# Hybrid encoder step on 8 cores: the prefix state by way of the mixed tokens (weighted keys times turned tokens, then value weights), with the band's norm done early

## The chip, the cores and the metric

One Trainium2 chip, one program on 8 of its cores, each core on its own 128 rows of the prompt. The metric is the device time of the slowest core in microseconds (us). The engines of a core are named as in the profile: PE is TensorE, DVE is VectorE, ACT is ScalarE, POOL is GpSimd, SP is SyncE, which issues the DMAs.

## What is computed

A two-layer encoder: gated linear attention (GLA), a feed-forward layer, banded attention, a feed-forward layer. The change touches one thing, the state with which GLA starts on a core. For each of 4 heads it is a sum over the 384 tokens ahead of the core's band:

```python
z = rmsnorm(x) @ w_in                       # k: 4 heads x 128, v: 4 heads x 256, a: 16
la = log_sigmoid(a @ w_gate2 + b_gate) / 16 # per head and key feature
b = cumsum(la, axis=tokens)
state = einsum('tk,tv->kv', k * exp(b_last - b), v)
```

With W the value weights of a head, v = xn @ W, so the same state is (weighted k)^T xn, taken first, times W. D_MODEL is 1024. Everything is float32. The large products are made from two rounded parts of each operand (hi and lo) in three matmuls: hi by hi, lo by hi, hi by lo.

## The kernel before

Each core runs five stages on the same engines: `prefix` (the state above), `gla` (656 tokens: 512 past, 16 sample, 128 own, called the band), a feed-forward tail, attention, a second tail. Tokens lie features by tokens, as [128, 8 chunks of features, tokens].

Weights come in units of 128 x 1024 elements, in the order of PREFIX_UNITS and the other lists. SP fetches a unit into one of 4 raw slots, ACT rounds it to w_hi (L256, called as `more()`), POOL subtracts to get w_lo (L263), and PE waits for that. A slot of w_hi and w_lo is free when the last bank that used its unit is filled. Each engine's instructions are written out in one order, which follows the list `fills`: a key of that list is one PSUM bank that PE fills. There are 8 banks in a ring.

The keys of the prefix are "pa" (the gate's rank-16 product, 24 matmuls of 384 columns), "pre_sum" (sum of squares), "pr" (its transposes), "pl" h (the gate of head h, from w_gate2), "pk" h (keys of head h, 24 matmuls of 384 columns), "pv" h,i (values of head h and tile i of 128 tokens, 24 matmuls of 256 columns), "pt" h,i (transpose of the weighted keys), and "ps" h (the state, L531, from p_klt and p_v). For each head ACT makes t1 and t2 from "pl" (Identity, Abs, Exp, Ln, L574 to L578), DVE the running sum and the difference to its end (`log_decay`, L626 to L633), ACT the decay (Exp, L594), and DVE weighs the keys (L651, L656).

The norm of the band is made inside the prefix by `Norm`: ACT squares 16 chunks (`square`, L353), PE sums them over features (`sums`, L361), ACT takes the root (L367), DVE the inverse (L374) and the scaled tokens (`scale`, L380), ACT rounds them into a_hi (L386) and POOL makes a_lo (`lower`, L391). GLA's first product, key ("a", 1), waits for a_lo chunk by chunk and for its own weight unit.

## Time and profile before

| what | us |
|---|---|
| median of 3 runs (1237.23 to 1351.19) | 1238.57 |
| the profiled execution, device time | 1236.08 |
| its slowest core, span in the trace | 1234.2 |
| the eight cores' spans | 1228.9 to 1234.2 |
| PE busy (97% of the span) | 1195.9 |
| DVE busy (47%) | 578.8 |
| ACT busy (37%) | 457.4 |
| POOL busy (26%) | 326.9 |

Times in the trace are counted from the start of the span. "Idle before" is what an engine waited ahead of an instruction, with what released it. Matmuls overlap: the time of one is longer than the step from one to the next, so the steps between starts are what is to be read.
### The profile page before, as it was taken

The page shows a single profiled execution, that of the slowest core. Times are in us where ns is not written, and L with a number is a line of the kernel's source. Part 1 is how long each engine was busy: PE and PEld are TensorE (multiplying, and loading weights), DVE is VectorE, ACT ScalarE, POOL GpSimd, SP SyncE. Part 2 cuts the span into 40 slices and gives each one's busy share as a digit, 9 for nine tenths or more (in the row PEclk, how much of TensorE's full clock was granted, in tenths as well). Part 3 has the DMA queues.
Part 4 walks back from the last instruction along what each step waited for, and adds up shares of the span by engine and source line. Part 5 has one row for each costly group of instructions (what it writes and reads, how often), then busy time and mean ns, then how long its engine had stood idle before and what let it go on. Part 6 is the DMA issues. An engine that isn't in the chain of part 4 may idle for free.

```text
span 1234.2 us, 20607 instructions; the slowest of 8 cores (1228.9 to 1234.2 us)
## 1 busy us (share of the span) xinstructions
PE 1195.9 (97%) x8411; PEld 1150.7 (93%) x8411; DVE 578.8 (47%) x1047; ACT 457.4 (37%) x836; POOL 326.9 (26%) x154
## 2 busy tenths in 40 slices
PE   6998999999999999999999999999999999899997
PEld 5978999898989999999999999999999997599997
DVE  3382135253527995657447744676722005332213
ACT  5874454534424652333223322344411224520001
POOL 4545303131302125423533251334433200000000
PEclk9999999999999999999999999999999999899999
DMA  8513212121106123323424332244522029578882
GB/s 253 156 33 102 70 35 69 36 65 39 35 35 201 35 99 130 112 89 131 145 81 145 106 129 98 86 133 147 151 86 69 1 102 316 211 225 272 270 270 75
DMA packets 44347, 149.35 MB, mean 121 GB/s; under 512 B 4896, under 2 KB 7712, under 8 KB 43968
## 3 DMA queue, kind: packets, MB, share of 16 engines
q1 hardware_dynamic: 44256, 148.05, 37.1%
q8 instruction: 68, 1.11, 0.4%
q14 instruction: 23, 0.19, 0.0%
HBM read 139.69 MB, written 10.31 MB: 122 GB/s over the span
## 4 chain that ended last, share of the span: by engine, by line
PE 89%; DVE 6%; ACT 3%; issue 1%; POOL 0%; DMA 0%; SPq 0%; DVEq 0%; ACTq 0%
PE ps L330 22%; PE ps L331 22%; PE ps L332 22%; PE ps L417 12%; PE ps L819 1%; PE ps L815 1%; PE ps L2003 1%; PE ps L803 1%; PE ps L2040 1%; PE ps L2054 1%; PE ps L2016 1%; DVE b_lo L1500 1%; PE ps L361 1%; DVE p_sq L380 1%; DVE acc L1421 1%
## 5 line engine op out<-in xcount | busy, mean ns | idle before, releaser
L263 POOL TENSOR_TENSOR w_lo<-w_raw,w_hi 128x1024 fp32r<-128x1024 f32 x116 | 281.9, 2434 | 653.1 <-ACT w_hi L256 653.0
L330 PE MATMUL ps<-a_hi,w_hi 128*128 128x328 f32 x840 | 266.7, 318 | 0.5 <-DVE w_lo L224 0.5
L331 PE MATMUL ps<-a_hi,w_lo 128*128 128x328 f32 x840 | 263.6, 314 | 0.0
L332 PE MATMUL ps<-a_lo,w_hi 128*128 128x328 f32 x840 | 262.8, 313 | 0.0
L330 PE MATMUL ps<-b_hi,w_hi 128*128 128x328 f32 (+1 forms) x608 | 194.6, 320 | 12.7 <-DVE b_lo L615 9.8
L331 PE MATMUL ps<-b_hi,w_lo 128*128 128x328 f32 (+1 forms) x608 | 193.2, 318 | 0.0
L332 PE MATMUL ps<-b_lo,w_hi 128*128 128x328 f32 (+1 forms) x608 | 192.2, 316 | 0.0
L256 ACT CAST w_hi<-w_raw 128x1024 fp32r<-128x1024 f32 x116 | 120.9, 1047 | 147.5 <-PE ps L332 127.8
L330 PEld LDWEIGHTS ps<-a_hi,w_hi 128*128 128x128 f32 x840 | 158.7, 189 | 4.6 <-issue 3.0
L331 PEld LDWEIGHTS ps<-a_hi,w_lo 128*128 128x128 f32 x840 | 158.6, 189 | 0.7
L332 PEld LDWEIGHTS ps<-a_lo,w_hi 128*128 128x128 f32 x840 | 158.5, 189 | 0.0
L330 PEld LDWEIGHTS ps<-b_hi,w_hi 128*128 128x128 f32 x608 | 115.7, 190 | 15.0 <-POOL w_lo L263 9.5
L331 PEld LDWEIGHTS ps<-b_hi,w_lo 128*128 128x128 f32 x608 | 115.9, 191 | 0.1
L332 PEld LDWEIGHTS ps<-b_lo,w_hi 128*128 128x128 f32 x608 | 116.0, 191 | 0.0
L330 PE MATMUL ps<-w_hi,a_hi 128*128 128x256 f32 x384 | 109.1, 284 | 0.0
L332 PE MATMUL ps<-w_lo,a_hi 128*128 128x256 f32 x384 | 107.9, 281 | 0.0
L331 PE MATMUL ps<-w_hi,a_lo 128*128 128x256 f32 x384 | 107.7, 281 | 0.0
L219 ACT CAST w_hi<-w_raw 128x512 fp32r<-128x512 f32 x77 | 46.5, 619 | 92.7 <-PE ps L332 32.5
L1470 DVE TENSOR_TENSOR res<-res,ps 128x328 f32<-128x328 f32 x80 | 39.4, 493 | 76.9 <-PE ps L332 76.8
L330 PEld LDWEIGHTS ps<-w_hi,a_hi 128*128 128x128 f32 x384 | 72.3, 188 | 0.9 <-issue 0.9
L332 PEld LDWEIGHTS ps<-w_lo,a_hi 128*128 128x128 f32 x384 | 72.3, 188 | 0.0
L331 PEld LDWEIGHTS ps<-w_hi,a_lo 128*128 128x128 f32 x384 | 72.3, 188 | 0.0
(238 smaller groups left out, 1878.9 us busy)
## 6 DMA issues: line engine op xcount, KB each, us to landing
w_raw<-in_weights SPq DMA_DIRECT2D x166, 512.0 KB, 4.7
w_late<-in_weights SPq DMA_DIRECT2D x56, 512.0 KB, 5.1
bias_row<-in_bias_own SPq DMA_DIRECT2D x16, 320.0 KB, 3.9
masked_bias<-bias_row SPq DMA_DIRECT2D x16, 320.0 KB, 2.3
k_bias<-masked_bias SPq DMA_DIRECT2D x13, 320.0 KB, 9.6
res<-in_x_band SPq DMA_DIRECT2D x1, 2624.0 KB, 13.6
res<-in_x_band SPq DMA_DIRECT2D x4, 656.0 KB, 10.0
res<-in_x_prefix SPq DMA_DIRECT2D x4, 384.0 KB, 7.1
```

The costliest lines, as they stand in the source:

```text
L219: act.copy(self.op_views(g, i)[0], self.block(g, name)).then_inc(self.op_rounded, 1)
L256: act.copy(self.halves(at, 2)[0], self.raw[:, u % RAW_RING, :]).then_inc(self.rounded, 1)
L263: pool.tensor_tensor(lo, self.raw[:, u % RAW_RING, :], f32(hi), ALU.subtract).then_inc(self.lowered, 1)
L330: pe.matmul(out, w_hi, x_hi, start=first, stop=False)
L331: pe.matmul(out, w_lo, x_hi, start=False, stop=False)
L332: return pe.matmul(out, w_hi, x_lo, start=False, stop=last)
L361: m = pe.matmul(bank[:, :HALF], self.c.ones, self.c.sq[:, i, :], start=k == 0, stop=k == DK - 1)
L380: dve.scalar_tensor_tensor(self.c.tmp[:, i, :], self.c.res[:, k, cols], self.c.gains[:, gain, k:k + 1], self.c.rms[:, cols], ALU.mult, ALU ...
L417: m = pe.matmul(out, w[:, k * P:(k + 1) * P], x[:, k, cols], start=k == 0, stop=k == count - 1)
L803: pe.matmul(out[:, :GDV], klt[r, i % 2, :], v[r, h % 2, i, :]).then_inc(c.banks.filled, 1)
L815: pe.matmul(out[:, j * P:j * P + n], v[:n, h % 2, i, f], sc[:n, 2 if i == SAMPLE else i % 2, :n], start=True, stop=False)
L1470: c.banks.done(dve.tensor_tensor(c.res[:, d, HALVES[n]], c.res[:, d, HALVES[n]], bank[:, :HALF], ALU.add), key)
```

## The change

The values of the prefix are not made any more. The 384 prefix tokens, as they were loaded, are transposed by PE ("px", 6 banks of 4 transposes of 128 x 128) and split by ACT and DVE into x_hi and x_lo, which lie in the memory of a_hi and a_lo. The keys of all four heads come first. Their weighted forms are transposed in one bank for each head ("pt" h), and split into p_klt_hi and p_klt_lo. Then "pg" pair,f multiplies 128 features f of the turned tokens with the weighted keys of two heads (3 token tiles by 3 products, 256 columns, 16 banks); ACT and DVE split the result, with the norm's gain, into g_hi and g_lo, in the memory of b_hi and b_lo. "ps" h is then `rows` on g and the value units (24 matmuls of 256 columns for each head). The factor 1/rms is squared into the weights of the keys, since it belongs to key and value.

The weight units come in the order a, the 4 key units, the 8 value units, then GLA's. The constants are fetched two units earlier, and the load of the band also waits for the last "px". The 16 squares, the sums and the roots of the band's norm stand between the keys, its 16 scalings beside the first eight "pg", and its 16 roundings and 16 subtractions all behind the last "pg", since a_hi and a_lo hold the turned tokens up to there. The subtractions move from POOL to DVE.

The diff, without what only renames:

```diff
@@ -77,8 +77,7 @@
-PREFIX_UNITS = [("a", 0), ("v", 0, 0), ("v", 0, 1), ("v", 1, 0), ("v", 1, 1), ("k", 0), ("v", 2, 0), ("v", 2, 1),
-                ("k", 1), ("k", 2), ("v", 3, 0), ("v", 3, 1), ("k", 3)]
+PREFIX_UNITS = [("a", 0)] + [("k", _h) for _h in range(GH)] + [("v", _h, _j) for _h in range(GH) for _j in range(2)]
...
@@ -352,26 +351,24 @@
-    def sums(self, pe):
-        for part, key in enumerate(self.keys):
-            bank = self.c.banks.open(pe, key)
...
-    def root(self, act):
-        for part, key in enumerate(self.keys):
...
-    def invert(self, dve):
-        for part, key in enumerate(self.keys):
...
+    def sums(self, pe, part):
+        bank = self.c.banks.open(pe, self.keys[part])
...
+    def root(self, act, part):
+        key = self.keys[part]
...
+    def invert(self, dve, part):
+        self.c.banks.taken(dve, self.keys[part])
...
-    def lower(self, pool, hi, lo):
+    def lower(self, dve, hi, lo):
...
-            pool.wait_ge(self.rounded, i + 1)
-            pool.tensor_tensor(lo[:, k, cols], self.c.tmp[:, i, :], f32(hi[:, k, cols]), ALU.subtract
-                               ).then_inc(self.lowered, 1)
+            dve.wait_ge(self.rounded, i + 1)
+            dve.tensor_tensor(lo[:, k, cols], self.c.tmp[:, i, :], f32(hi[:, k, cols]), ALU.subtract
+                              ).then_inc(self.lowered, 1)
...
@@ -439,43 +436,53 @@
-    fills = [("pa",), ("pre_sum",), ("pv", 0, 0), ("pv", 0, 1), ("pv", 0, 2)] + [("pr", i) for i in range(NT)]
-    fills += [("pl", 0)] + values(1) + [("pk", 0), ("pl", 1), ("pv", 2, 0)] + turns(0) + [("pv", 2, 1), ("ps", 0)]
-    fills += [("pv", 2, 2), ("pk", 1)] + [("mix_norm", "sum", n) for n in range(2)] + [("pl", 2)] + turns(1)
-    fills += [("pk", 2), ("ps", 1), ("pl", 3), ("pv", 3, 0)] + turns(2) + [("pv", 3, 1), ("ps", 2), ("pk", 3)]
-    fills += [("pv", 3, 2)] + turns(3) + [("ps", 3)]
-    c.banks.plan(fills)
+
+    def mixes(pair, some):
+        return [("pg", pair, f) for f in some]
+
+    sums = [("mix_norm", "sum", n) for n in range(2)]
+    turns = [("px", i, j) for i in range(NT) for j in range(2)]
+    fills = [("pa",), ("pre_sum",)] + turns + [("pk", 0), ("pl", 0), ("pl", 1), ("pk", 1), ("pl", 2), ("pk", 2), ("pl", 3)]
+    fills += [("pt", 0), ("pk", 3), ("pt", 1), sums[0], ("pt", 2), sums[1], ("pt", 3)]
+    fills += mixes(0, range(DK)) + mixes(1, [0]) + [("ps", 0)] + mixes(1, range(1, 4)) + [("ps", 1)]
+    fills += mixes(1, range(4, DK)) + [("ps", 2), ("ps", 3)]
+    early = fills[:fills.index(("pl", 1))]
+    c.banks.plan(early, {("pk", 0): ("pre_sum",)})
+    c.banks.ring += 1
+    c.banks.plan(fills[len(early):])
     c.w.last_fill[U["a", 0]] = ("pa",)
     for h in range(GH):
-        c.w.last_fill.update({U["v", h, 0]: ("pv", h, NT - 1), U["v", h, 1]: ("pv", h, NT - 1), U["k", h]: ("pk", h)})
-    SQUARE_AT = values(1) + turns(0) + values(2)[:2]
-
-    SCALE_AT = {("mix_norm", "sum", 0): range(0, 4), ("ps", 1): range(4, 10), ("pl", 3): range(10, 2 * DK)}
-    ROUND_AT = {("pv", 3, 0): range(0, 4), ("pt", 2, NT - 1): range(4, 8), ("pv", 3, 1): range(8, 12),
-                ("pk", 3): range(12, 2 * DK)}
+        c.w.last_fill.update({U["v", h, 0]: ("ps", h), U["v", h, 1]: ("ps", h), U["k", h]: ("pk", h)})
+
+    MORE_AT = {("pa",): 1, sums[0]: 1, ("pg", 1, 1): 1, ("pg", 1, 2): 1, ("pg", 1, 4): 1, ("pg", 1, 5): 1, ("ps", 3): 2}
+    MORE_AT.update({("pk", h): 1 for h in range(GH)})
+    SQUARE_AT = {("pl", 2): 3, ("pk", 2): 3, ("pl", 3): 3, ("pt", 0): 3, ("pk", 3): 4}
+    SCALE_AT = {("pg", 0, f): range(2 * f, 2 * f + 2) for f in range(DK)}
+    DECAY_AT = {("pl", 1): 0, ("pl", 2): 1, ("pl", 3): 2, ("pt", 0): 3}
...
-    a_t, rms, rms_rows = place("p_a", [RANK, PRE]), place("p_rms", [P, PRE]), place("p_rms_rows", [P, NT])
-    root = place("p_root", [P, PRE])
-    t1, t2, b, dif, kl, total = (place(f"p_{n}", [P, PRE]) for n in ("t1", "t2", "b", "dif", "kl", "total"))
-    v, klt = place("p_v", [P, 2, NT, GDV]), place("p_klt", [P, NT, P])
+    t1, t2, b, kl, total = (place(f"p_{n}", [P, PRE]) for n in ("t1", "t2", "b", "kl", "total"))
+    dif = [place("p_dif", [P, PRE]), c.rms[:, :PRE]]
+    rms, root = c.acc[:, :PRE], total
+    klt_hi, klt_lo = (place(f"p_klt_{n}", [P, NT, NQK], F32R) for n in ("hi", "lo"))
     sq = c.sq.rearrange("p i t -> p (i t)")[:, :4 * PRE].rearrange("p (i t) -> p i t", t=PRE)
+    x_hi, x_lo = (t.rearrange("p k t -> p (k t)")[:, :NT * D].rearrange("p (i d) -> p i d", d=D)
+                  for t in (c.a_hi, c.a_lo))
+    g_hi, g_lo = c.b_hi[:, :, :NQK], c.b_lo[:, :, :NQK]
...
@@ -484,16 +491,16 @@
         for i in range(DK // 2):
             k = slice(2 * i, 2 * i + 2)
             sp.dma_start(c.res[:, k, :PRE], a["x_prefix"][:, k, :]).then_inc(x_in[i], 16)
-        for u in range(1, RAW_RING):
-            c.w.fetch(sp, u)
+        c.w.fetch(sp, 1)
         sp.dma_start(c.consts, a["consts"]).then_inc(const_in, 16)
         sp.dma_start(c.w_gate2, a["w_gate2"]).then_inc(const_in, 16)
-        for u in range(RAW_RING, RAW_RING + 3):
+        for u in range(2, RAW_RING + 1):
             c.w.fetch(sp, u)
         sp.wait_ge(lowered, DK)
         sp.wait_ge(squared, DK)
+        c.banks.full(sp, turns[-1])
         sp.dma_start(c.res, a["x_band"]).then_inc(band_in, 16)
-        for u in range(RAW_RING + 3, STARTS[1] + RAW_RING):
+        for u in range(RAW_RING + 1, STARTS[1] + RAW_RING):
             c.w.fetch(sp, u)
...
@@ -507,31 +514,42 @@
+            elif kind == "px":
+                i, j = key[1:]
+                for k in range(4 * j, 4 * j + 4):
+                    m = pe.transpose(out[:, (k - 4 * j) * P:(k - 4 * j + 1) * P], c.res[:, k, i * P:(i + 1) * P], c.ident)
+                m.then_inc(c.banks.filled, 1)
...
-            elif kind == "pv":
-                rows(pe, c, U["v", key[1], 0], key, c.b_hi, c.b_lo, key[2] * P)
...
+            elif kind == "pg":
+                pair, f = key[1:]
+                for h in (2 * pair, 2 * pair + 1):
+                    c.banks.taken(pe, ("pt", h))
+                for turn in turns:
+                    c.banks.taken(pe, turn)
+                out = c.banks.open(pe, key)[:, :MIXED]
+                w, x = slice(f * P, (f + 1) * P), slice(pair * MIXED, (pair + 1) * MIXED)
+                for i in range(NT):
+                    m = product(pe, out, x_hi[:, i, w], x_lo[:, i, w], klt_hi[:, i, x], klt_lo[:, i, x],
+                                i == 0, i == NT - 1)
+                m.then_inc(c.banks.filled, 1)
             elif kind == "ps":
-                out, h = c.banks.open(pe, key), key[1]
-                for i in range(NT):
...
-                    m = pe.matmul(out[:, :GDV], klt[:, i, :], v[:, h % 2, i, :], start=i == 0, stop=i == NT - 1)
-                m.then_inc(c.banks.filled, 1)
+                h = key[1]
+                c.banks.taken(pe, ("pg", h // 2, DK - 1))
+                rows(pe, c, U["v", h, 0], key, g_hi, g_lo, h * P)
...
@@ -576,36 +594,32 @@
-            elif kind == "pv":
-                h, i = key[1:]
-                if i == 0:
-                    more()
...
-                c.banks.done(act.activation(v[:, h % 2, i, :], bank[:, :GDV], ACT.Copy, scale=rms_rows[:, i:i + 1]), key)
-                if i == NT - 1:
-                    more()
-                    if h == GH - 1:
-                        more()
+                act.copy(klt_hi[:, :, heads(h)], bank[:, :PRE].rearrange("p (i t) -> p i t", t=P)
+                         ).then_inc(klt_rounded, 1)
+            elif kind == "pg":
...
+                act.activation(g_hi[:, f, pair * MIXED:(pair + 1) * MIXED], bank[:, :MIXED], ACT.Copy,
+                               scale=c.gains[:, G_MIX0, f:f + 1]).then_inc(g_rounded, 1)
+            elif kind == "mix_norm":
+                if key[2] == 0:
+                    c.banks.taken(act, ("pk", GH - 1))
+                band.root(act, key[2])
+            if key in DECAY_AT:
+                h = DECAY_AT[key]
+                act.wait_ge(acc, 3 * h + 3)
+                act.activation(dif[h % 2], dif[h % 2], ACT.Exp, scale=-1.0 / TAU).then_inc(decay, 1)
-                for _ in range(2):
+                for _ in range(SQUARE_AT[key]):
                     band.square(act, squares[0])
                     squares[0] += 1
-            band.round(act, c.a_hi, ROUND_AT.get(key, ()))
+            if key == ("pg", 1, DK - 1):
+                band.round(act, c.a_hi, range(2 * DK))
+        more()
...
@@ -628,9 +642,18 @@
+            if h >= 2:
+                c.banks.taken(dve, ("pk", h - 2))
+            dve.tensor_scalar(dif[h % 2], b, b[:, PRE - 1:], None, ALU.subtract).then_inc(acc, 1)
+
+        def weigh(h):
+            dve.wait_ge(decay, h + 1)
+            dve.tensor_tensor(dif[h % 2], dif[h % 2], rms, ALU.mult).then_inc(scaled, 1)
+            dve.wait_ge(scaled, h + 1)
+            bank = c.banks.full(dve, ("pk", h))
             if h:
-                c.banks.taken(dve, ("pk", h - 1))
-            dve.tensor_scalar(dif, b, b[:, PRE - 1:], None, ALU.subtract).then_inc(acc, 1)
+                c.banks.full(dve, ("pt", h - 1))
+            c.banks.done(dve.tensor_tensor(kl, bank[:, :PRE], dif[h % 2], ALU.mult), ("pk", h))
...
             kind = key[0]
...
+                dve.tensor_tensor(rms, rms, rms, ALU.mult).then_inc(inverse, 1)
...
+                c.banks.done(dve.tensor_tensor(x_lo[:, i, cols], bank, f32(x_hi[:, i, cols]), ALU.subtract), key)
...
+                if key[1]:
+                    weigh(key[1] - 1)
+                if key[1] == GH - 1:
+                    weigh(GH - 1)
...
+                c.banks.done(dve.tensor_tensor(klt_lo[:, :, heads(h)], bank[:, :PRE].rearrange("p (i t) -> p i t", t=P),
+                                               f32(klt_hi[:, :, heads(h)]), ALU.subtract), key)
+            elif kind == "pg":
...
+                c.banks.done(dve.scalar_tensor_tensor(g_lo[:, f, cols], bank[:, :MIXED], c.gains[:, G_MIX0, f:f + 1],
+                                                      f32(g_hi[:, f, cols]), ALU.mult, ALU.subtract), key)
...
+            if key == ("pg", 1, DK - 1):
+                band.lower(dve, c.a_hi, c.a_lo)
...
-        for u in range(STARTS[1] + 1):
-            c.w.lower(pool, u)
-        band.lower(pool, c.a_hi, c.a_lo)
-        for u in range(STARTS[1] + 1, STARTS[1] + AHEAD):
+        for u in range(STARTS[1] + AHEAD):
             c.w.lower(pool, u)
```

## Rows read from the trace of the kernel before

**Rows 1.** The page: the chain that ended last, its shares by engine.

```profile
PE 89%; DVE 6%; ACT 3%; issue 1%; POOL 0%; DMA 0%; SPq 0%; DVEq 0%; ACTq 0%
```

**Rows 2.** Busy us by stretch: PE, PEld, DVE, ACT, POOL, clock, DMA share, GB/s.

```profile
96.50:97.00 0.50, 0.50 (x3) 0.45 (x3) 0.00 (x0) 0.49 (x1) 0.50 (x1) 0.79 0.00 0
...
98.00:99.00 1.00, 1.00 (x6) 1.00 (x5) 0.77 (x3) 0.00 (x0) 1.00 (x3) 0.50 0.14 16
...
100.00:100.50 0.50, 0.50 (x4) 0.50 (x4) 0.00 (x0) 0.00 (x0) 0.50 (x1) 0.79 1.18 377
```

**Rows 3.** PE in order of time: start, us, instruction, idle before it; first half.

```profile
17.68 0.91 PE L509 MATMUL ps<-p_total,consts 128*128 128x384 f32 x2 [0.65 <-DMA w_gate<-in_w_gate]
...
28.49 0.49 PE L513 MATMUL ps<-consts,p_root 128*128 128x128 f32 x3
28.91 0.91 PE L517 MATMUL ps<-p_a,w_gate 16*128 16x384 f32 x2
29.74 0.39 PE L330 MATMUL ps<-w_hi,b_hi 128*128 128x256 f32 x1
...
38.37 0.34 PE L330 MATMUL ps<-b_hi,w_hi 128*128 128x384 f32 x1
...
42.68 0.91 PE L517 MATMUL ps<-p_a,w_gate 16*128 16x384 f32 x2
```

**Rows 4.** PE in order of time, behind the keys: norm sums, states, GLA's start.

```profile
57.98 8.99 PE L361 MATMUL ps<-p_sq,consts 128*128 128x328 f32 x32
...
83.88 1.53 PE L531 MATMUL ps<-p_v,p_klt 128*128 128x256 f32 x6 [1.84 <-issue]
...
94.58 0.55 PE L525 MATMUL ps<-consts,p_kl 128*128 128x128 f32 x3 [2.12 <-DVE p_kl L656]
95.80 1.95 PE L531 MATMUL ps<-p_v,p_klt 128*128 128x256 f32 x6 [0.68 <-issue]
97.19 0.83 PE L330 MATMUL ps<-a_hi,w_hi 128*128 128x328 f32 x1
...
106.73 0.79 PE L778 MATMUL ps<-g_a,w_gate 16*128 16x328 f32 x2 [0.56 <-issue]
```

**Rows 5.** ACT in order of time, from the gate of head 0.

```profile
31.08 0.60 ACT L574 ACTIVATE p_t<-ps,small 128x384 f32<-128x384 f32 x1
...
32.31 1.28 ACT L577 ACT_TABLE_LOAD   x1
33.61 0.53 ACT L577 ACTIVATE p_t<-p_t 128x384 f32<-128x384 f32 x1
...
35.45 0.53 ACT L578 ACTIVATE p_t<-p_t 128x384 f32<-128x384 f32 x1
35.88 1.04 ACT L256 CAST w_hi<-w_raw 128x1024 fp32r<-128x1024 f32 x1
...
37.19 0.83 ACT L353 ACTIVATE p_sq<-res 128x328 f32<-128x328 f32 x2
```

**Rows 6.** DVE in order of time: decay sums, the norm's scaling.

```profile
36.01 0.56 DVE L626 SCALAR_TENSOR_TENSOR p_t<-p_t 128x384 f32<-128x384 f32 x1 [6.83 <-ACT p_t L578]
36.60 0.96 DVE L628 TENSOR_TENSOR_SCAN p_b<-consts,p_t 128x384 f32<-128x384 f32 x1
...
78.80 2.91 DVE L380 SCALAR_TENSOR_TENSOR p_sq<-res,small,rms 128x328 f32<-128x328 f32 x6
...
86.03 6.75 DVE L380 SCALAR_TENSOR_TENSOR p_sq<-res,small,rms 128x328 f32<-128x328 f32 x6
```

**Rows 7.** Groups by line and shape up to 110 us: busy us, mean ns.

```profile
L263 POOL TENSOR_TENSOR w_lo<-w_raw,w_hi 128x1024 fp32r<-128x1024 f32 x18 | 44.1, 2468 | 51.3 <-ACT w_hi L256 51.3
...
L374 DVE RECIPROCAL rms<-rms 128x328 f32<-128x328 f32 x2 | 4.4, 2204 | 4.2 <-ACT rms L367 4.2
```

**Rows 8.** POOL in order of time: the band's subtractions.

```profile
84.35 16.23 POOL L391 TENSOR_TENSOR a_lo<-p_sq,a_hi 128x328 fp32r<-128x328 f32 x16
```

More of the change, by code:

```diff
@@ L353, in square @@
         act.activation(self.c.sq[:, i, :], self.c.res[:, k, cols], ACT.Square).then_inc(self.squared, 1)
[L355 to L374 removed]
+    def sums(self, pe, part):
+        bank = self.c.banks.open(pe, self.keys[part])
+        for k in range(DK):
+            i = part * DK + k
+            pe.wait_ge(self.squared, i + 1)
+            m = pe.matmul(bank[:, :HALF], self.c.ones, self.c.sq[:, i, :], start=k == 0, stop=k == DK - 1)
+        m.then_inc(self.c.banks.filled, 1)
+    def root(self, act, part):
+        key = self.keys[part]
+        bank = self.c.banks.full(act, key)
+        self.c.banks.done(act.activation(self.c.rms[:, self.parts[part]], bank[:, :HALF], ACT.Sqrt, bias=self.c.eps,
+                                         scale=1.0 / D), key)
+    def invert(self, dve, part):
+        self.c.banks.taken(dve, self.keys[part])
+        rms = self.c.rms[:, self.parts[part]]
+        dve.reciprocal(rms, rms).then_inc(self.inverse, 1)
     def scale(self, dve, gain, some):
@@ L516, in _ @@
                 out, h = c.banks.open(pe, key), key[1]
-                pe.matmul(out[:, :PRE], c.w_gate2[:, h * P:(h + 1) * P], a_t).then_inc(c.banks.filled, 1)
-            elif kind == "pv":
-                rows(pe, c, U["v", key[1], 0], key, c.b_hi, c.b_lo, key[2] * P)
+                pe.matmul(out[:, :PRE], c.w_gate2[:, heads(h)], a_t).then_inc(c.banks.filled, 1)
             elif kind == "pk":
@@ L557, in _ @@
             more()
-        mine = [x for x in fills if x != ("pv", 2, 0)]
-        mine.insert(mine.index(("pv", 2, 1)), ("pv", 2, 0))
-        for key in mine:
+        for key in fills:
             kind = key[0]
-            if kind in ("pa", "pk") and key != ("pk", GH - 1):
+            for _ in range(MORE_AT.get(key, 0)):
                 more()
@@ L578, in _ @@
                 act.activation(t2, t2, ACT.Ln, bias=1.0).then_inc(soft, 1)
-            elif kind == "pv":
-                h, i = key[1:]
-                if i == 0:
-                    more()
+            elif kind == "pt":
+                h = key[1]
                 bank = c.banks.full(act, key)
-                c.banks.taken(act, ("pr", i))
-                if h >= 2:
-                    c.banks.full(act, ("ps", h - 2))
-                c.banks.done(act.activation(v[:, h % 2, i, :], bank[:, :GDV], ACT.Copy, scale=rms_rows[:, i:i + 1]), key)
-                if i == NT - 1:
-                    more()
-                    if h == GH - 1:
-                        more()
-            elif kind == "pk":
-                act.wait_ge(acc, 3 * key[1] + 3)
-                act.activation(dif, dif, ACT.Exp, scale=-1.0 / TAU).then_inc(decay, 1)
-            elif kind == "pt":
-                h, i = key[1:]
-                bank = c.banks.full(act, key)
-                if h:
-                    c.banks.full(act, ("ps", h - 1))
-                c.banks.done(act.copy(klt[:, i, :], bank[:, :P]), key)
-            elif kind == "mix_norm" and key[2] == 0:
-                band.root(act)
```

67 lines of the change are left out of this document (31 added, 36 removed).

## The prediction

> **What bounds the kernel now.** I read the page first. PE is the chain that ended last for 89% of the span, DVE 6%, ACT 3% [rows 1]. So the time is PE's work, plus the places where PE waits or runs slowly. The change touches only the prefix, which ends where GLA's first product starts, at 97.19 us [rows 4]. The question is when that start comes afterwards, and how long that product takes. Next I read PE in order of time. Nearly all steps are back to back. The exceptions are small: 0.65 us for the constants ahead of the sum of squares [rows 3], and 1.84, 2.12 and 0.68 us around the last two states [rows 4]. Behind the last ones PE runs at half clock: the granted clock is 0.79 over the half microsecond from 96.5, 0.50 at 98 to 99, 0.79 over the half microsecond from 100.0 [rows 2]. That is about 3.4 us at 1.2 in place of 2.4 GHz, 1.7 us lost, after more than 2 us in which PE hardly worked. With smaller gaps at the first weights there are some 8 us of waits and 1.7 us of slow clock that a better order could win.
>
> **PE's work.** Three value tiles take from 29.74 to 38.37, 2.88 us each, so 0.12 us for a matmul of 256 columns; a key product takes from 38.37 to 42.68, 4.3 us; a gate product about 0.85 us; the three transposes from 28.49 to 28.91, 0.14 us each [rows 3]. A state takes 1.3 us (83.88, with the keys behind it) [rows 4]. Removed: 12 value tiles 34.5, 4 states 5.2, the "pr" transposes 0.4, together 40.1 us. Added: 24 transposes 3.4, 16 "pg" of 9 matmuls 17.3, 4 "ps" of 24 matmuls 11.5, together 32.2 us. Keys, gates, the 12 transposes of weighted keys and the norm's sums (8.99 us at 57.98 [rows 4]) stay. PE's work falls by 7.9 us.
>
> **What must now hide the decays.** Before, the values were the work that PE did while ACT and DVE made the decays. Now only the keys (17 us) stand there, so I walk the other engines through the new order.
>
> PE ends the sum of squares at about 18 (the constants come two units earlier, and 17.68 was a wait of 0.65 for them [rows 3]); 3.4 for "px", 4.3 for the first key and 0.85 for the gate of head 0 bring it to 26.4. ACT takes 4.9 us for a gate with both table loads (31.08 to 35.98), and 3.6 where the Exp table is already in; a decay is a load and an Exp, 1.85 us; a weight unit about 1.0; a square 0.37, two starting 37.19 and taking 0.83 [rows 5]. ACT may start on head 1 only when DVE has made the running sum of head 0, 0.6 + 1.0 us after ACT's Ln [rows 6]. So from 26.4: head 0 4.9, the wait 1.6, head 1 4.9, decay 1.85, heads 2 and 3 with a decay each 2 x 5.45, the last decay 0.55; that is 51.1. In between stand 16 squares (5.9), four weight units (4.0) and two copies of turned keys (0.9, my estimate from the squares): 61.9. The Sqrt table and the first root, 1.85, end at 63.7.
>
> PE meanwhile is through three keys and four gates at 37.6 and waits for the weighted keys of head 0. Those come after decay 0 (39.7) and two DVE operations of 0.56: 40.8, a wait of 3 us. It waits again for head 1 (47.2), then for the squares. None of this matters yet, since ACT is late anyway.
>
> DVE then makes two inverses of 2.2 us each [rows 7] and two halves of the turned keys, 0.5 each, since its order sets them between: 69.1. Now it takes the first eight "pg". After each it scales two chunks of the band, at 2.91 / 6 = 0.48 us [rows 6]. The eighth "pg" lies behind 14 of them: 14 x 0.48 + 8 x 0.4 (0.56 for 384 columns [rows 6], so about 0.4 for 256) = 9.9 us, 79.0. PE has had the eight and a ninth filled by about 71. **"ps" 0 needs the eighth split in two, so PE stands for some 8 us.** That is the largest wait, and before had none like it.
>
> **The tail.** From 79.0: "ps" 0 2.9, three "pg" 3.2, "ps" 1 2.9, four "pg" 4.3: 92.3. The value units are free of this: each is rounded when a "ps" frees its slot, and POOL's 2.47 us [rows 7] fits under the "pg". PE then goes on with "ps" 2 and 3, after about 1 us for the last split, until 99.0. GLA's first product, however, needs its weight unit. ACT rounds that unit only behind 16 roundings of the band (16 x 0.37 = 5.9, by the squares of the same width): 92.3 + 0.45 + 5.9 + 1.0 + 2.45 on POOL = 102.1. PE waits 3.1 us more. DVE's 16 subtractions, about 0.5 each, run just behind ACT's roundings, and the product takes them chunk by chunk, so I cost them at nothing; without that cover they would be 8 us. POOL loses them (84.35, 16.23 us [rows 8]), which gains nothing, since POOL is not late in the new order.
>
> GLA's first product took from 97.19 to about 106.2, with 1.7 of slow clock in it, so 7.3 at full clock. 102.1 + 7.3 + 0.7 = 110.1 for the next product, against 106.73 [rows 4]: 3.4 us later. PE's own work, 7.9 us less, is more than eaten by waits. The clock is still to come. Bounds for a fall are 0 and, by the rows, 1.7 us [rows 2]. After 8 us of standing, and after 3 us where 2.12 and 0.68 were enough before, I take 1.7 both times: 6.8 us later. From there PE's queue is full, and the shift goes through to the end.
>
> The sum against its own execution: 1236.1 + 6.8 = 1242.9. The median of the runs lies 2.5 above that execution, so 1245.
>
> **A weighing.** On ACT the table load at 32.31 lasts 1.28, and the Exp starts at 33.61, so the load costs its 1.28 and 0.02 [rows 5]. The Trainium skill, "ScalarE: Activation LUTs", section "What ACT_TABLE_LOAD costs", adds a drain of about 1.38 us to each switch; by that the ten loads on the walk above would make it 13.8 us longer. The trace shows no such drain here.
>
> **Rivals.**
> - *The waits stay hidden, faster than before.* If ACT's walk is 9 us shorter than I make it, or the scalings don't hold the eighth "pg", the two big waits shrink to those of before and PE's saving is what remains: 1236.1 - 7.9 = 1228.2, by the median 1231. With all waits and the slow clock gone as well it is 1221. For it: the trace has PE at work 97% of the time with much the same decays. Against it: those had 34.5 us of values to hide under. It decides from the point where "ps" 0 can start before about 72.
> - *POOL slows the scalings.* One scaling takes 0.48, but six took 6.75, 1.13 each, when POOL was making a_lo at the same time [rows 6, 8]. If POOL were at work from 69 to 79 it would add 14 x 0.65 = 9 us: 1254 by the median. Against it: POOL's last unit ahead of this is rounded at about 62 and done by 65. The Trainium skill, "SBUF — State Buffer", section "SBUF: two separate sides", calls the port pair that DVE and GpSimd share an exclusive lock, held for a whole instruction. By that the trace agrees: 1.13 is 0.48 and most of a POOL instruction of 16.23 / 16 = 1.01.
> - *Every table load costs its drain.* Ten of them on the walk, 1.38 longer each as an estimate from that page: 1245 + 14 = 1259. One chance in 100, by the row at 33.61.
> - *The shift is taken up in GLA.* Then 1239. It would need waits of PE there that a later start uses up, and PE is busy 97% of the whole span already.
>
> **How the numbers follow.** The forecast with its own range (one clock fall or two, 2 us either way, 1241 to 1249) has 0.55; faster by the first rival 0.27, with a fifth of it below 1229; POOL 0.1; taken up in GLA 0.05; drains and anything larger 0.03. The range 1229 to 1254 leaves out about 0.1 to 0.15. Two per cent is 25 us, about what a measurement of this kernel can tell from no change. The first rival reaches it not even with every wait gone (17 us), and the second neither; so faster 0.01, within 0.97, slower 0.02.
>
> **What the profile will show.** Step by step: PE busy falls by about 8 us; PE idle some 3 us before the first "pt"; a long idle of 6 to 9 us before the first "ps", released by DVE; an idle of about 3 us before GLA's first product, released by POOL's w_lo; ACT nearly without idle from 26 to 64; the scalings at 0.48. GLA's first product starts near 102 at full clock, or 2 to 4 us later with the clock falls. I am wrong if "ps" 0 starts before 75, if the scalings take 1 us, or if the first product waits for a_lo in place of its weights.

## The result, and the profile after

The changed kernel takes 1245.1 us (median of 20 runs) against 1239.5 for the kernel before (20 runs). The ratio is 1.0048, with a 95% interval of 1.0024 to 1.0071. It is slower, by an amount well inside 2%: 5.9 us. The ratios of this document leave out executions in a slower state of the chip, 6 of the 20 before and 2 of the 20 now, without which the two medians are 1237.9 and 1244.9. The forecast was 1245, and the range 1229 to 1254. The profiled execution took 1242.64, with a slowest core of 1240.9 us against 1234.2 before.

The page of the changed kernel: span, busy times, and the engines' shares of the chain that ended last.

```profile
span 1240.9 us, 20575 instructions; the slowest of 8 cores (1235.0 to 1240.9 us)
...
PE 1191.4 (96%) x8360; PEld 1147.7 (92%) x8360; DVE 585.9 (47%) x1087; ACT 462.0 (37%) x838; POOL 310.6 (25%) x138
...
PE 86%; DVE 5%; ACT 5%; issue 2%; DMA 1%; SPq 0%; POOL 0%; DVEq 0%; ACTq 0%
```

PE works 4.5 us less than before and the span is 6.7 us longer. PE's share of the chain went from 89% [rows 1] to 86%, so PE is waited on less and waits more. PE in order of time shows which. These are, from 17 us on, the rows with a wait of more than 1 us ahead of them, and the starts of the stages (start, us, instruction, idle before it and its releaser).

```profile
17.70 2.78 PE L521 MATMUL ps<-consts,res 128*128 128x128 f32 x24
...
40.14 0.90 PE L533 MATMUL ps<-consts,p_kl 128*128 128x128 f32 x3 [3.44 <-DVE p_kl L656]
...
53.94 1.37 PE L359 MATMUL ps<-p_sq,consts 128*128 128x328 f32 x4 [2.96 <-ACT p_sq L352]
...
60.44 0.36 PE L329 MATMUL ps<-p_klt_hi,a_hi 128*128 128x256 f32 x1
...
77.03 0.58 PE L329 MATMUL ps<-w_hi,b_hi 128*128 128x256 f32 x1 [6.63 <-DVE b_lo L692]
...
94.19 0.39 PE L329 MATMUL ps<-w_hi,b_hi 128*128 128x256 f32 x1 [1.08 <-DVE b_lo L692]
...
103.58 0.64 PE L329 MATMUL ps<-a_hi,w_hi 128*128 128x328 f32 x1 [3.47 <-POOL w_lo L262]
...
113.16 0.79 PE L814 MATMUL ps<-g_a,w_gate 16*128 16x328 f32 x2 [0.56 <-issue]
...
116.91 0.81 PE L814 MATMUL ps<-g_a,w_gate 16*128 16x328 f32 x2
```

GLA's first product starts at 103.58, where it stood at 97.19, and the next product at 113.16, where it stood at 106.73 [rows 4]. The whole loss of 6.4 us has happened by then, and GLA gives nothing back. The two waits behind the keys are as forecast: 6.63 us for the eighth "pg", split late by DVE, and 3.47 us for the weight unit from POOL.

The busy times by stretch (PE, PEld, DVE, ACT, POOL, granted clock, DMA share, GB/s) show what each long wait drags behind it.

```profile
40.00:44.00 4.00, 3.86 (x13) 3.86 (x14) 0.78 (x3) 3.89 (x6) 2.20 (x1) 0.50 0.15 14
...
54.00:60.00 6.00, 5.97 (x23) 3.94 (x24) 2.89 (x6) 6.00 (x14) 2.36 (x1) 1.00 0.00 0
...
70.00:77.00 7.00, 0.40 (x4) 0.18 (x2) 7.00 (x17) 0.47 (x1) 0.00 (x0) 0.70 0.00 0
77.00:82.00 5.00, 4.97 (x23) 4.97 (x24) 1.31 (x3) 0.00 (x0) 0.00 (x0) 0.50 0.00 0
82.00:84.00 2.00, 2.00 (x15) 2.00 (x15) 0.42 (x1) 1.11 (x2) 0.25 (x1) 0.73 0.03 8
...
103.50:107.00 3.50, 3.42 (x12) 3.42 (x13) 0.06 (x1) 0.00 (x0) 3.50 (x3) 0.51 0.53 150
```

In these stretches PE works at half clock three times, each time just behind a wait of 3.4 us or more; behind the wait of 2.96 us, ahead of 53.94, the clock is 1.00. In the stretch 70 to 77 DVE is busy for all 7.00 us, PE and ACT for 0.40 and 0.47 and POOL not at all: it is DVE's queue that PE waits for.

The other engines in order of time in these stretches, POOL, ACT and DVE:

```profile
60.31 2.39 POOL L262 TENSOR_TENSOR w_lo<-w_raw,w_hi 128x1024 fp32r<-128x1024 f32 x1 [0.43 <-ACT w_hi L255]
...
100.51 10.04 POOL L262 TENSOR_TENSOR w_lo<-w_raw,w_hi 128x1024 fp32r<-128x1024 f32 x4 [5.71 <-ACT w_hi L255]
...
61.55 0.54 ACT L365 ACTIVATE rms<-ps,small 128x328 f32<-128x328 f32 x1
...
93.52 5.97 ACT L383 CAST a_hi<-p_sq 128x328 fp32r<-128x328 f32 x16
99.39 3.88 ACT L255 CAST w_hi<-w_raw 128x1024 fp32r<-128x1024 f32 x4
...
62.11 2.20 DVE L371 RECIPROCAL rms<-rms 128x328 f32<-128x328 f32 x1 [2.24 <-ACT rms L365]
...
67.55 1.02 DVE L377 SCALAR_TENSOR_TENSOR p_sq<-res,small,rms 128x328 f32<-128x328 f32 x2
...
94.06 7.26 DVE L388 TENSOR_TENSOR a_lo<-p_sq,a_hi 128x328 fp32r<-128x328 f32 x16
```

ACT's first root is at 61.55, behind a table load. DVE scales at 0.5 us a chunk, since POOL ended at 62.7 and starts again only at 83.8. The 16 roundings of the band (5.97 us) stand ahead of the weight unit on ACT, and the product waits for that unit's w_lo on POOL. DVE's 16 subtractions take 0.45 us each, and POOL is idle until the last two. The first of POOL's four units, begun at 100.51 beside those two, takes 3.02 us, where a unit alone takes 2.4.

### The profile page after: what moved, and what is told of

It reads as the page before. It is cut to its first block, busy times and chain, and to the rows that moved or that the text cites. A ratio compares the mean times of both kernels' runs of the same rounds, so it can differ in the third digit from the quotient of the medians.

```text
span 1240.9 us, 20575 instructions; the slowest of 8 cores (1235.0 to 1240.9 us)
## 1 busy us (share of the span) xinstructions
PE 1191.4 (96%) x8360; PEld 1147.7 (92%) x8360; DVE 585.9 (47%) x1087; ACT 462.0 (37%) x838; POOL 310.6 (25%) x138
## 4 chain that ended last, share of the span: by engine, by line
PE 86%; DVE 5%; ACT 5%; issue 2%; DMA 1%; SPq 0%; POOL 0%; DVEq 0%; ACTq 0%
PE ps L329 22%; PE ps L330 21%; PE ps L331 21%; PE ps L414 12%; PE ps L855 1%; PE ps L851 1%; PE ps L839 1%; PE ps L2090 1%; PE ps L2076 1%; DMA k_bias<-masked_bias 1%; PE ps L2039 1%; PE ps L2052 1%; DVE acc L1457 1%; DMA res<-in_x_prefix 1%; DVE a_lo L1463 1%
```

## The experiments

The theory: two places hold PE back, the 14 scalings ahead of the eighth "pg" on DVE, and the 16 roundings ahead of GLA's first unit on ACT; the clock falls follow from them. The rivals: the wait would only move, or the subtractions, now on DVE, would be late next. Ratios are to the kernel before. Each diff is against the changed kernel unless it says otherwise. DK is 8.

**1. The scalings later.** e1 moves all 16 behind the eighth "pg":

```diff
-    SCALE_AT = {("pg", 0, f): range(2 * f, 2 * f + 2) for f in range(DK)}
+    SCALE_AT = {("pg", 0, DK - 1): range(0, 4), ("pg", 1, 0): range(4, 8), ("pg", 1, 1): range(8, 10),
+                ("pg", 1, 2): range(10, 12), ("pg", 1, 3): range(12, 16)}
```

> One edit to the changed kernel: the 16 scalings of the band stand behind the eighth to twelfth pg in DVE's order, in place of two behind each of the first eight. My theory (DVE's scalings hold the split of the eighth pg, so PE stands 6.6 us ahead of the first ps, and its clock falls there): the first ps starts near 71 in place of 77.0, the wait is under 1.5 us, the clock stays at 1.00, and the time is 7 to 9 us shorter, about 1237. The wait of 3.5 us ahead of GLA's first product stays. Rival, that ACT's chain of decays bounds the prefix from start to end: the first ps moves by less than 2 us, or the wait comes back one for one ahead of the third ps, and the time stays within 2 us of 1245.

Measured: 1.0009 (0.9998 to 1.0020). About 5 us are won on the changed kernel, where 7 to 9 were expected. The first "ps" starts at 71.72 with no wait, so its wait was the scalings' doing. But a new wait came up at the third "ps". PE, DVE and POOL of this kernel in order of time:

```profile
71.72 0.39 PE L329 MATMUL ps<-w_hi,b_hi 128*128 128x256 f32 x1
...
90.84 0.58 PE L329 MATMUL ps<-w_hi,b_hi 128*128 128x256 f32 x1 [5.73 <-DVE b_lo L693]
...
99.77 0.42 PE L329 MATMUL ps<-a_hi,w_hi 128*128 128x328 f32 x1 [0.87 <-POOL w_lo L262]
...
71.58 1.96 DVE L377 SCALAR_TENSOR_TENSOR p_sq<-res,small,rms 128x328 f32<-128x328 f32 x4
...
76.84 4.59 DVE L377 SCALAR_TENSOR_TENSOR p_sq<-res,small,rms 128x328 f32<-128x328 f32 x2
...
76.06 5.01 POOL L262 TENSOR_TENSOR w_lo<-w_raw,w_hi 128x1024 fp32r<-128x1024 f32 x2 [13.36 <-ACT w_hi L255]
```

Four scalings take 1.96 us while POOL is idle, and two take 4.59 while POOL makes w_lo. All 16 take 15.3 us here, and 8.2 in the changed kernel. The move frees PE at one place and puts the scalings beside POOL, where they cost the wait again, a stage later. What is won is that GLA's product starts 3.8 us earlier than in the changed kernel, behind a wait of only 0.87, and so at full clock: the next product, at 107.77, is 5.4 us earlier. (Ahead of the norm's sums PE waits 3.70 us here, and the clock is at 0.50 from 55 to 58; as in the changed kernel ACT's chain is late there.)

**2. The unit first.** e2 lets ACT round GLA's first unit in the middle of the band's roundings, and so one unit fewer behind the last "ps":

```diff
-    MORE_AT = {("pa",): 1, sums[0]: 1, ("pg", 1, 1): 1, ("pg", 1, 2): 1, ("pg", 1, 4): 1, ("pg", 1, 5): 1, ("ps", 3): 2}
+    MORE_AT = {("pa",): 1, sums[0]: 1, ("pg", 1, 1): 1, ("pg", 1, 2): 1, ("pg", 1, 4): 1, ("pg", 1, 5): 1, ("ps", 3): 1}
...
-                band.round(act, c.a_hi, range(2 * DK))
+                band.round(act, c.a_hi, range(DK))
+                more()
+                band.round(act, c.a_hi, range(DK, 2 * DK))
```

> One edit to the changed kernel: ACT rounds GLA's first weight unit between the 8th and the 9th rounding of the band, in place of behind the 16th. My theory (the weight unit, late behind the roundings, holds GLA's first product): POOL has the unit ready near 101, where the last ps ends, the wait of 3.5 us ahead of the product goes to under 1 us and with it the fall of the clock, 3 to 5 us shorter, about 1241. The wait ahead of the first ps stays at 6.6. Rival, that a_lo is what is late: the product's wait stays, put down to DVE's subtractions, and the time does not change.

Measured: 1.0049 (1.0032 to 1.0066), so nothing won. The product starts at 99.05 in place of 103.58, and then waits for a_lo: the rival was right. The PE rows and DVE's 16 subtractions:

```profile
108.83 0.42 PE L329 MATMUL ps<-a_hi,w_hi 128*128 128x328 f32 x1 [1.86 <-DVE a_lo L388]
...
110.10 1.41 PE L816 MATMUL ps<-g_a,w_gate 16*128 16x328 f32 x2 [0.56 <-issue]
...
116.86 0.85 PE L816 MATMUL ps<-g_a,w_gate 16*128 16x328 f32 x2
...
92.11 3.97 DVE L388 TENSOR_TENSOR a_lo<-p_sq,a_hi 128x328 fp32r<-128x328 f32 x8
...
96.92 11.86 DVE L388 TENSOR_TENSOR a_lo<-p_sq,a_hi 128x328 fp32r<-128x328 f32 x8 [0.83 <-ACT a_hi L383]
```

Eight subtractions take 3.97 us with POOL idle and 11.86, 1.48 each, with POOL at work. The waits for a_lo are 0.63 and 1.86 us, and the next product, at 110.10, is still 3.1 us earlier than in the changed kernel. The rest goes to the clock, which falls behind these waits and is 0.50 over all of 112 to 116: from here to the second gate product PE takes 6.76 us (to 116.86), where the changed kernel takes 3.75 (113.16 to 116.91). There the two kernels are level. In the changed kernel the 16 roundings ahead of the unit are also what keeps POOL idle during the subtractions.

**3. Both.**

> Both edits together, the scalings late and the weight unit early. My theory: the two waits are separate and add, 10 to 13 us shorter than the changed kernel, about 1233, which is 5 us under the kernel before: PE's 7.9 us less work shows once the waits are gone. Rival, that one wait covers the other: no better than the better of the two alone, about 1237. Rival, that PE's saving is not real (the turned tokens cost what the values did): GLA's first product starts no earlier than before's 97.2.

Measured: 1.0045 (1.0030 to 1.0060). The expected sum of the two gains did not come. The product starts at 100.86 and waits 0.64 and 1.86 us for a_lo; the next product is at 112.35, and as in e2 the clock is at 0.50 over 112 to 116. Each edit takes a wait away by putting DVE's work beside POOL's.

**4. The subtractions back on POOL**, ahead of the unit, as in the kernel before:

```diff
-        for u in range(STARTS[1] + AHEAD):
+        for u in range(STARTS[1]):
+            c.w.lower(pool, u)
+        band.lower(pool, c.a_hi, c.a_lo)
+        for u in range(STARTS[1], STARTS[1] + AHEAD):
             c.w.lower(pool, u)
```

> One part of the change undone in the changed kernel: the band's 16 subtractions go back from DVE to POOL, ahead of GLA's first weight unit in POOL's order. At 1.01 us each POOL ends them near 94 + 16 = 110 and the unit near 112.5, so GLA's first product starts near 112.5 in place of 103.6: 9 us slower than the changed kernel, about 1254. If the move to DVE cost or gained nothing of its own (rival: the product takes the chunks as they come, and the unit is all that matters), within 2 us of 1245.

Measured: 1.0104 (1.0089 to 1.0119), some 7 us slower than the changed kernel, where 9 were expected. POOL's 16 subtractions take 13.52 us here, 0.85 each and not 1.01, with DVE nearly idle beside them. PE waits 10.49 us where it had waited 3.47:

```profile
110.70 0.64 PE L329 MATMUL ps<-a_hi,w_hi 128*128 128x328 f32 x1 [10.49 <-POOL w_lo L262]
```

So within the new order the move of the subtractions to DVE is worth 7 us.

**5. Half of the scalings later.** e5 leaves one scaling behind each of the first eight "pg" and puts two behind each of the next four:

```diff
-    SCALE_AT = {("pg", 0, f): range(2 * f, 2 * f + 2) for f in range(DK)}
+    SCALE_AT = {("pg", 0, f): range(f, f + 1) for f in range(DK)}
+    SCALE_AT.update({("pg", 1, f): range(8 + 2 * f, 10 + 2 * f) for f in range(4)})
```

> Between the changed kernel and the run with late scalings: one scaling behind each of the first eight pg, the other eight two by two behind the ninth to twelfth. If each scaling ahead of the eighth pg costs its 0.47 us one for one, the first ps starts 7 x 0.47 = 3.3 us earlier, near 73.7, the wait ahead of it is near 3.4 in place of 6.6. My theory after the run with late scalings (VectorE's scalings and POOL's weight units exclude each other): the six scalings behind the tenth to twelfth pg meet POOL's four units and take over 1 us each in place of 0.47, and ps 2 waits some 2 to 4 us in place of 1.1. Rival (it was only the number of scalings behind the ninth pg that was late): they take 0.47 and ps 2 waits 1.1.

Measured: 1.0034 (1.0018 to 1.0049). The first wait is half as long as in the changed kernel, and the two pairs of scalings that meet POOL take 4.24 and 4.87 us:

```profile
73.39 0.58 PE L329 MATMUL ps<-w_hi,b_hi 128*128 128x256 f32 x1 [3.44 <-DVE b_lo L693]
...
93.95 0.58 PE L329 MATMUL ps<-w_hi,b_hi 128*128 128x256 f32 x1 [4.45 <-DVE b_lo L693]
```

Seven scalings fewer ahead of the eighth "pg" made its wait 3.2 us shorter (6.63 to 3.44), 0.46 each, the price of one scaling. That settles the first wait in size. As in e1, a new wait stands ahead of the third "ps", 4.45 us. The clock is at 0.50 behind both, over 73.3 to 79 and 94 to 99, and only 1.7 us are won on the changed kernel.

**6. The scalings where POOL is idle.** e6 makes them in one block behind the ninth "pg", and ACT takes two units one "pg" later, so that POOL starts later:

```diff
-    MORE_AT = {("pa",): 1, sums[0]: 1, ("pg", 1, 1): 1, ("pg", 1, 2): 1, ("pg", 1, 4): 1, ("pg", 1, 5): 1, ("ps", 3): 2}
+    MORE_AT = {("pa",): 1, sums[0]: 1, ("pg", 1, 2): 1, ("pg", 1, 3): 1, ("pg", 1, 4): 1, ("pg", 1, 5): 1, ("ps", 3): 2}
-    SCALE_AT = {("pg", 0, f): range(2 * f, 2 * f + 2) for f in range(DK)}
+    SCALE_AT = {("pg", 0, DK - 1): range(0, 4), ("pg", 1, 0): range(4, 16)}
```

> The run with late scalings, with the two kept apart: 4 scalings behind the eighth pg and 12 behind the ninth, and the first two value units of the second half rounded one pg later each, so that POOL starts some 2 us later. My theory (the port is what made the late scalings slow): the first twelve take 0.47 each, the wait of 5.7 ahead of ps 2 goes to about 1, GLA's first product starts near 95 with the clock at 1.00, and the time is 3 to 5 us under the run with late scalings, about 1234, so 3 to 4 us under the kernel before. Rival (DVE's 7.7 us of scalings do not fit anywhere between the first and the third ps): the wait ahead of ps 2 stays over 4 us and the time within 1 us of 1238.

Measured: 1.0004 (0.9994 to 1.0014). PE, POOL and DVE in order of time:

```profile
98.73 0.64 PE L329 MATMUL ps<-a_hi,w_hi 128*128 128x328 f32 x1 [5.41 <-POOL w_lo L262]
...
93.73 11.96 POOL L262 TENSOR_TENSOR w_lo<-w_raw,w_hi 128x1024 fp32r<-128x1024 f32 x4 [3.35 <-ACT w_hi L255]
...
75.06 5.73 DVE L377 SCALAR_TENSOR_TENSOR p_sq<-res,small,rms 128x328 f32<-128x328 f32 x12
...
87.27 9.20 DVE L388 TENSOR_TENSOR a_lo<-p_sq,a_hi 128x328 fp32r<-128x328 f32 x16
```

The scalings cost 0.48 us again and both long waits at the states are gone. But 3 to 5 us under e1 were expected, and less than 1 came. The product, expected at 95, started at 98.73: POOL began its unit at 93.73, while DVE was subtracting, and ended it 4.95 us later, for what takes 2.4 alone; the other three of its four units take 7.0 us, 2.3 each. DVE meanwhile made its last seven or so subtractions without a hitch, up to 96.4, so POOL waited through several of them and not through one. The blocking works in both directions: at 88 it was the other way round, and one subtraction stood some 2.6 us behind POOL's unit before. So the 16 took 9.20 us, against 7.26. Behind its wait of 5.41 us PE works at half clock, and the next product comes only at 109.31.

**7. The same, with the unit behind the 12th rounding.** e7 is e6 with `range(12)`, `more()`, `range(12, 16)` in the edit of e2.

> The run before this one, and GLA's first weight unit rounded by ACT behind the 12th of the 16 roundings. Where the unit came behind the 8th, its product then waited for a_lo, since eight subtractions ran beside POOL at 1.48 us each. Behind the 12th only four can. My theory: GLA's first product starts 1.5 us earlier, near 93.5, its wait under 1 us, no wait for a_lo, and the time 1 to 2 us under the run before this one. Rival: the last four still collide and the second half of the product waits 1 to 3 us for a_lo, no gain.

Measured: 0.9999 (0.9988 to 1.0009). The product starts at 91.98, 11.6 us earlier than in the changed kernel, but it crawls behind the subtractions, and the next product is at 105.62. No wait for a_lo had been expected:

```profile
97.63 0.39 PE L329 MATMUL ps<-a_hi,w_hi 128*128 128x328 f32 x1 [1.79 <-DVE a_lo L388]
...
100.11 0.64 PE L329 MATMUL ps<-a_hi,w_hi 128*128 128x328 f32 x1 [1.79 <-DVE a_lo L388]
...
84.56 17.95 DVE L388 TENSOR_TENSOR a_lo<-p_sq,a_hi 128x328 fp32r<-128x328 f32 x16
```

**8. The squares on DVE.** e8 takes the 16 squares from ACT, which was late from 26 to 62 us, and puts 5, 7 and 4 of them behind the gates of heads 1, 2 and 3 on DVE; four scalings follow each inverse and two each of the first four "pg", and the unit is rounded as in e7. The method that it adds, without its calls:

```diff
+    def square_dve(self, dve, i):
+        _, part, k, cols = self.chunks[i]
+        x = self.c.res[:, k, cols]
+        dve.tensor_tensor(self.c.sq[:, i, :], x, x, ALU.mult).then_inc(self.squared, 1)
```

> From the changed kernel with the unit behind the 12th rounding: the 16 squares of the band go from ACT to DVE (5, 7 and 4 behind the gates of heads 1 to 3, where DVE waits for ACT), and the scalings stand right behind the two inverses and the first four pg. ACT's chain loses 5.9 us ahead of the root. My theory (ACT's chain of decays, squares and roots sets when DVE may start): the first inverse starts near 57 in place of 62.1, the scalings end before 70, the first ps starts near 69 to 70 with no wait over 1.5 us, GLA's first product near 91, and the time is 12 to 15 us under the changed kernel, about 1231. Rival (the Exp and Ln chain alone holds it, the squares were hidden in its gaps): the inverse starts less than 2 us earlier and the time is no better than the run that keeps the scalings clear of POOL.

Measured: 1.0033 (1.0020 to 1.0046), a miss. Core 0 of this kernel, PE and DVE in order of time:

```profile
55.60 0.55 PE L539 MATMUL ps<-consts,p_kl 128*128 128x128 f32 x3 [4.09 <-DVE p_kl L661]
...
75.00 0.38 PE L329 MATMUL ps<-w_hi,b_hi 128*128 128x256 f32 x1 [2.81 <-DVE b_lo L704]
...
46.41 4.52 DVE L357 TENSOR_TENSOR p_sq<-res 128x328 f32<-128x328 f32 x7
```

Seven squares hold DVE from 46.4 to 50.9, ahead of the running sum that ACT's next decay waits for. The late chain moved from ACT's queue to DVE's. A second loss is the one of e6: POOL begins GLA's first unit at 94.40 beside DVE's subtractions (89.41 to 96.68), and PE waits 3.46 us for it, up to 98.94. (Core 0 stands here because the slowest core, 5, starts its first sum of squares, L522, 5.2 us behind it, at 21.54 against 16.36. That is the same blocking at a place which the edit leaves alone: on core 5 POOL starts on w_lo at 15.71, ahead of the last two instructions of DVE that the sum waits for, and each of these takes 2.71 us in place of 0.61 and 0.55.)

**9 and 10. POOL out of the way.** e9 is e7, but DVE itself makes the w_lo of GLA's first unit, between two subtractions, and POOL waits until that is done. e10 does it behind the 8th in place of the 12th. Both keep the MORE_AT and SCALE_AT of e7, which are left out here. e10:

```diff
-                band.round(act, c.a_hi, range(2 * DK))
+                band.round(act, c.a_hi, range(DK))
+                more()
+                band.round(act, c.a_hi, range(DK, 2 * DK))
...
-                band.lower(dve, c.a_hi, c.a_lo)
+                band.lower(dve, c.a_hi, c.a_lo, range(DK))
+                dve.wait_ge(c.w.lowered, c.w.count[STARTS[1] - 1] + 1)
+                c.w.lower(dve, STARTS[1])
+                band.lower(dve, c.a_hi, c.a_lo, range(DK, 2 * DK))
...
-        for u in range(STARTS[1] + AHEAD):
+        for u in range(STARTS[1]):
+            c.w.lower(pool, u)
+        pool.wait_ge(c.w.lowered, c.w.count[STARTS[1]] + 1)
+        for u in range(STARTS[1] + 1, STARTS[1] + AHEAD):
             c.w.lower(pool, u)
```

> From the run that kept the scalings clear of POOL and rounded GLA's first weight unit behind the 12th rounding: DVE makes this unit's w_lo itself, between its 12th and 13th subtraction of the band, and POOL starts with the unit behind it. There the 16 subtractions took 17.95 us beside POOL's units, where they take 7.3 alone. My theory (the two engines exclude each other, so the order of the last ten microseconds decides): the subtractions take 7 to 9 us, the unit on DVE under 1.5, GLA's first product starts near 91 to 94 with a wait under 1.5 and does not wait for a_lo, the product behind it starts near 100 in place of 105.6, and the time is 5 to 6 us under the kernel before, about 1232. That is what PE's 7.9 us less work leaves with 2 to 3 us of waits more than before. Rival (PE's saving is not there, the waits only change their place): the next product starts no earlier than 105 and the time is within 2 us of the kernel before.

> The run in which DVE makes w_lo of GLA's first unit, with that unit behind the 8th in place of the 12th rounding and subtraction. There PE waited 2.7 us for it and its clock fell. By the rows of that run the unit's rounding may start when the third ps is filled, 0.7 us ahead of where it stood, and DVE reaches it four subtractions (2.4 us) sooner. My theory: GLA's first product starts 1.5 to 2.5 us earlier, with a wait near 0.5 to 1.2, and with so short a wait the clock stays at 1.00 (1.4 us); the next product starts near 102 in place of 105, and the time is 2 to 4 us less, about 1231 to 1232. Rival: the last eight subtractions, now beside POOL's next units, hold the second half of the product by 1 us or more, and nothing is gained.

Measured: e9 0.9978 (0.9969 to 0.9988); e10 0.9960 (0.9943 to 0.9977). Both beat the kernel before, e9 by about 3 us, where 5 to 6 were expected, and e10 by about 5; e10 beats the changed kernel by about 11. In e9 the unit came too late (its core 0, PE in order of time, and a stretch):

```profile
95.49 0.42 PE L329 MATMUL ps<-a_hi,w_hi 128*128 128x328 f32 x1 [2.68 <-DVE w_lo L262]
...
105.07 0.79 PE L822 MATMUL ps<-g_a,w_gate 16*128 16x328 f32 x2 [0.56 <-issue]
...
90.00:105.00 15.00, 11.84 (x72) 11.36 (x71) 8.91 (x23) 6.80 (x12) 8.49 (x3) 0.89 0.60 196
```

e10's page, its core 0 in order of time (PE, DVE), and a stretch of it:

```profile
PE 1186.9 (97%) x8360; PEld 1142.4 (93%) x8360; DVE 586.8 (48%) x1088; ACT 462.0 (38%) x838; POOL 310.7 (25%) x137
...
92.70 0.41 PE L329 MATMUL ps<-a_hi,w_hi 128*128 128x328 f32 x1 [1.03 <-DVE w_lo L262]
...
100.71 0.78 PE L822 MATMUL ps<-g_a,w_gate 16*128 16x328 f32 x2 [0.56 <-issue]
...
85.59 5.92 DVE L388 TENSOR_TENSOR a_lo<-p_sq,a_hi 128x328 fp32r<-128x328 f32 x8
91.44 1.21 DVE L262 TENSOR_TENSOR w_lo<-w_raw,w_hi 128x1024 fp32r<-128x1024 f32 x1
92.57 3.36 DVE L388 TENSOR_TENSOR a_lo<-p_sq,a_hi 128x328 fp32r<-128x328 f32 x8
...
90.00:105.00 15.00, 13.41 (x91) 12.13 (x89) 7.76 (x20) 8.90 (x17) 10.31 (x4) 1.00 0.67 179
```

DVE makes w_lo in 1.21 us, half of POOL's 2.4, and the last subtractions cost 0.42. The next product is at 100.71, 6.0 us ahead of the kernel before and 12.4 ahead of the changed one, and the granted clock stays at 1.00 in this stretch. From the product's start to the next one are 8.0 us here and 9.6 in e9, whose wait of 2.68 us was followed by half clock: the fall costs 1.6 us, and the wait 1.6 more than in e10. PE's busy time is 9.0 us under that of before, though the clock still falls twice in e10, at 40 and at 54.5. So PE's saving is real; the changed kernel had lost it, and more, in waits.

## Why the prediction was right, and which of its steps missed

The time came out as forecast: the shift was put at 6.8 us, and is 6.4 at the next product, 6.6 between the two profiled executions and 5.9 by the ratio. In part the steps' errors cancelled, as the points below say. The mechanism is shown: the scalings cause the first wait (e1 removes it, e5 halves it at 0.46 us a scaling); the unit's place behind the roundings delays the product (e2 starts it 4.5 us earlier, though without gain, and e4 later); and without the waits the new order is faster than the old (e10).

Point by point:

- *The start.* The 24 transposes took 2.54 us (17.70 to 20.24) and not 3.4, 0.11 each. The price of 0.14 came from a group of only three.
- *ACT's walk to the roots.* Forecast to end at 63.7, measured 62.1; 0.8 of the difference is there when head 0's gate starts, at 25.58 and not 26.4. A table load at 26.79 takes 1.28 and the Exp starts at 28.08, so there is no drain, as [rows 5] had said. The walk has the ten table loads that were counted, and ends earlier than forecast; that rival is out.
- *The waits at the weighted keys.* The first was forecast at 3 us up to 40.8 and measured 3.44 up to 40.14. The second did not occur. In its place PE fell to half clock over 40 to 44 and was itself slow enough to meet head 1's keys. I had counted clock falls only behind the two late waits; this third one, 40.14 to about 45.4, was hidden by ACT's chain, as the forecast said of everything there.
- *The wait for "ps" 0.* Forecast 8 us up to 79.0, measured 6.63 up to 77.03. Of the 2.0 us between the two ends, 1.6 are those of ACT's walk.
- *The clock falls.* Priced at 1.7 each. The one at the states cost about 2.8 (the first "ps" 5.3 us long where 2.85 is its time at full clock, and the "pg" behind it 0.4), the term of the sum that was sized too low. It ate 1.1 of the 2.0 us that the earlier start of "ps" 0 had gained; POOL's unit, below, ate 0.6 more. That the product starts at 103.58, where the sum with one fall had 103.8, is luck to this extent. GLA's first product takes 9.6 us to the next one against 9.5 before, so the fall there is as large as that of before [rows 2]; e10 without a fall takes 8.0, so it is 1.6, and the 1.7 was right for it.
- *The wait for the unit.* Forecast 3.1, measured 3.47, released by POOL's w_lo, as said.
- *PE's busy time.* Forecast to fall by 8 us, measured 4.5. I took the work at full clock for the busy time: matmuls at half clock are busy longer (a step of 0.21 us in the first "ps" in place of 0.12), and the changed kernel has more of them. e10, with none at the states and the product, has 9.0 less. How the 9.0 divides is not shown; the transposes alone were priced 0.9 too high.
- *The subtractions cost nothing.* Nearly so: PE never waits for a_lo, but the last two hold POOL's unit up, 3.02 us for 2.4, so some 0.6 of the 3.47 us at the product are theirs. And the cover was more than I wrote. I named as cover that they run behind ACT's roundings; they also need POOL idle, and without that eight of them take 11.9 us (e2) and 16 take 18 (e7), where I had written 8 for all.

The rival "POOL slows the scalings" did not happen in the changed kernel, since POOL was idle from 62.7 to 83.8, and is right as a mechanism: it decided most of the experiments. The Trainium skill, "SBUF — State Buffer", section "SBUF: two separate sides", says of a DVE instruction with two SBUF inputs and a GpSimd instruction that reads SBUF that whichever starts first has the shared ports for its whole duration, and the other is blocked. The runs agree, in both directions: a pair of scalings at 4.6 us for 1.0 (e1), POOL's unit at 4.95 us for 2.4 (e6). They show more: in e6 POOL did not get in between DVE's subtractions, and waited until all were done. The splits of "pg", which read one operand from PSUM, stay at 0.48 us beside POOL (e10: 0.48 at 81.99 and at 85.19 while POOL is busy, as at 69.63 while it is idle).

The prediction's row for it, 1.13 us a scaling as 0.48 and most of POOL's 1.01, leaves out that POOL's 1.01 was stretched as well: alone it is 0.85 (e4).

My own expectations of e1, e2, e3, e6, e7 and e8 missed for this one reason and its like: I moved work in one queue and priced it at its old duration, where a new neighbour doubled or tripled it, or (e8) where it stood ahead of something that another engine waited for. e9 reached half of what was expected. In e2, e3, e6, e7 and e9 a fall of the clock behind the wait that was left took more.

Open: PE's waits at the first weighted keys and ahead of the norm's sums stand in e10 as well, with 3.44 and 3.32 us, and behind both the clock is at 0.50. They belong to the chain of decays that goes back and forth between ACT and DVE. e8, which moved the squares in blocks of 5 and 7, shortens it little: its second inverse starts at 63.60, against 64.64 in the changed kernel. Single squares between DVE's steps were not tried.

## What to carry to other kernels

Work taken from the bounding engine pays only if the other engines' queues are done in time without it: walk each queue in its order, and find which instruction will be last at every place where PE needs something. When DVE and POOL work on SBUF at the same time, give a two-operand instruction its duration beside the other engine, not its duration alone, and place optional work where the other one is idle, or give both to the one engine. A short wait can cost more than itself, as in e2 and e9: read the granted clock behind it, some microseconds further on too.
